# Second layer's experts computed with plain fp32 products in two 64-column halves of the array

## What was changed

It touches only the experts of the second layer (`l == DEPTH - 1`); the first layer's keep their code.

- Each of the six loads of an expert now takes 512 full rows of 4 KB of one matrix: gate in two loads, up in two, down in two. Buffers are released by the products themselves (`s_ng`, `s_nu`, `s_nd`), half a matrix at a time.
- No rounding and no splitting: `high_pieces`, `low_pieces` and `split_xe` are not called. Gate and up are plain fp32 products, as down was.
- The 1024 output columns of each matrix are made as two products of 512 columns with the same 64 tokens as weights: columns 0 to 511 go to partitions 0 to 63 of a bank, columns 512 to 1023 to partitions 64 to 127 of the same bank. The two alternate, call by call.
- The gate is silu(a) = 0.5 a (1 + tanh(a / 2)): one ACT instruction and two DVE instructions, each 128 x 512.
- The hidden activations are turned by four 128 x 128 transposes and copied once.
- The output is stored as 128 x 512 and added to `y_dram` as 128 half rows of 2 KB, with an index list of 128 entries (2 * index + half), made once by DVE and PE after the top 64. POOL copies one more index column for each gather.
- PE's order is gate(e), turn_hs(e-1), turn_xe(e+1), down(e-1), up(e); PSUM banks alternate between experts.

```diff
+        xeT_n = [at(136 + 2 * s, [KC, CAP_X]) for s in range(2)]
+        sg_n = [at(140 + 2 * s, [512]) for s in range(2)]
+        hsT_n = [at(144 + 2 * s, [4, 2, CAP_X]) for s in range(2)]
+        y_n = [at(148 + 2 * s, [512]) for s in range(2)]
...
                 def load_unit(e, part, slot):
-                    if part < 4:
+                    if l == DEPTH - 1:
+                        half = part % 2
+                        src = (wg, wu, wd)[part // 2][e, :, 4 * half:4 * half + 4, :]
+                        dst = unit[slot].rearrange("p (c n) -> p c n", n=D)
+                    elif part < 4:
...
+                for e in range(1, NE if l == DEPTH - 1 else 0):
+                    for half in range(2):
+                        sp.wait_ge(s_ng, 2 * (e - 1) + half + 1)
+                        load_unit(e, half, SLOT[half])
+                    if e >= 2:
+                        for half in range(2):
+                            sp.wait_ge(s_nd, 2 * (e - 2) + half + 1)
+                            load_unit(e - 1, 4 + half, SLOT[4 + half])
+                    for half in range(2):
+                        sp.wait_ge(s_nu, 2 * (e - 1) + half + 1)
+                        load_unit(e, 2 + half, SLOT[2 + half])
...
+                def gather_n(e):
+                    pool.tensor_copy(idc_n[:, e % 4:e % 4 + 1], idxT_n[:, e:e + 1]).then_inc(s_nid, 1)
+                    pool.tensor_copy(idc[0:M, e % 4:e % 4 + 1], idxT[0:M, e:e + 1]).then_inc(s_idc, 1)
...
+                for e in range(NE if l == DEPTH - 1 else 0):
+                    if e + 2 < NE:
+                        gather_n(e + 2)
+                    pool.wait_ge(s_nid, e + 1)
+                    pool.wait_ge(s_ny, e + 1)
+                    pool.wait_ge(s_sct, 16 * E)
+                    pool.indirect_dma_start(out=y_dram[l].rearrange("t (h n) -> (t h) n", h=2),
+                                            out_offset=bass.IndirectOffsetOnAxis(idc_n[:, e % 4:e % 4 + 1], 0),
+                                            in_=y_n[e % 2], in_offset=None, compute_op=ALU.add).then_inc(s_sct, 16)
...
+                def gate_up_n(e, part):
+                    out, done = pb(2 * part + e % 2), (s_ng, s_nu)[part]
+                    if e >= 2:
+                        pe.wait_ge((s_na, s_nh)[part], e - 1)
+                    for u in range(2):
+                        slot = SLOT[2 * part + u]
+                        pe.wait_ge(s_w[slot], 16 * (NE * l + e + 1))
+                        w = unit[slot].rearrange("p (c n) -> p c n", n=D)
+                        for c in range(4):
+                            for h in range(2):
+                                mm = pe.matmul(out[CAP_X * h:CAP_X * h + CAP_X, :], xeT_n[e % 2][:, 4 * u + c, :],
+                                               w[:, c, 512 * h:512 * h + 512],
+                                               start=(u == 0 and c == 0), stop=(u == 1 and c == 3))
+                        mm.then_inc(done, 1)
...
+                    for e in range(NE):
+                        pe.wait_ge(s_nxc, e + 1)
+                        gate_up_n(e, 0)
+                        if e:
+                            turn_hs_n(e - 1)
+                        if e + 1 < NE:
+                            turn_xe_n(e + 1)
+                        if e:
+                            down_n(e - 1)
+                        gate_up_n(e, 1)
...
+                def tanh_gate_n(e):
+                    act.wait_ge(s_ng, 2 * e + 2)
+                    if e >= 2:
+                        act.wait_ge(s_nht, e - 1)
+                    act.activation(sg_n[e % 2], pb(e % 2), ACT.Tanh, scale=0.5).then_inc(s_nta, 1)
...
+                    for e in range(NE):
+                        tanh_gate_n(e)
+                        if e + 1 < NE:
+                            modulate_xe_n(e + 1)
+                        if e:
+                            store_y_n(e - 1)
...
+                    dve.scalar_tensor_tensor(g, g, 1.0, pb(e % 2), ALU.add, ALU.mult).then_inc(s_na, 1)
...
+                    dve.scalar_tensor_tensor(g, g, 0.5, pb(2 + e % 2), ALU.mult, ALU.mult).then_inc(s_nh, 1)
...
+                    for e in range(NE):
+                        hidden_gate_n(e)
+                        if e:
+                            store_hidden_n(e - 1)
+                        hidden_up_n(e)
```

More of the change, by code:

```diff
@@ L540, in _ @@
                     sp.dma_start(xn_dram[l][P * t:P * t + P, :], fxn[n % 2]).then_inc(s_fst[n % 2], 16)
-                for e in range(NE):
+                for e in range(1, NE if l == DEPTH - 1 else 0):
[9 more added lines that the diff above has]
+                        load_unit(e, 2 + half, SLOT[2 + half])
+                    if e == NE - 1:
+                        for half in range(2):
+                            sp.wait_ge(s_nd, 2 * (e - 1) + half + 1)
+                            load_unit(e, 4 + half, SLOT[4 + half])
+                for e in range(NE if l < DEPTH - 1 else 0):
                     E = NE * l + e
@@ L672, in split_xe @@
                     pool.tensor_tensor(lo, full, hi.bitcast(F32), ALU.subtract).then_inc(s_xs, 1)
[L674 to L677, removed]
+                def gather_n(e):
+                    E = NE * l + e
+                    pool.tensor_copy(idc_n[:, e % 4:e % 4 + 1], idxT_n[:, e:e + 1]).then_inc(s_nid, 1)
+                    pool.tensor_copy(idc[0:M, e % 4:e % 4 + 1], idxT[0:M, e:e + 1]).then_inc(s_idc, 1)
+                    pool.wait_ge(s_idc, E + 1)
+                    if e >= 2:
+                        pool.wait_ge(s_nxt, e - 1)
+                    pool.indirect_dma_start(out=xe[e % 2][0:M], out_offset=None, in_=xn_dram[l],
+                                            in_offset=bass.IndirectOffsetOnAxis(idc[0:M, e % 4:e % 4 + 1], 0)
+                                            ).then_inc(s_g[e % 2], 16)
+                if l == DEPTH - 1:
+                    gather_n(0)
+                    gather_n(1)
+                else:
+                    gather(0)
+                    gather(1)
+                    split_xe(0)
+                for e in range(NE if l == DEPTH - 1 else 0):
+                    E = NE * l + e
+                    if e + 2 < NE:
[6 more added lines that the diff above has]
+                                            in_=y_n[e % 2], in_offset=None, compute_op=ALU.add).then_inc(s_sct, 16)
+                for e in range(NE if l < DEPTH - 1 else 0):
                     E = NE * l + e
@@ L974, in down, with turn_xe_n @@
                     mm.then_inc(s_wf, 1)
-                turn_xe(0)
-                for e in range(NE):
+                def turn_xe_n(e):
+                    E = NE * l + e
+                    pe.wait_ge(s_g[e % 2], 16 * (E // 2 + 1))
+                    if e:
+                        pe.wait_ge(s_nxc, e)
+                    for c in range(KC):
+                        mm = pe.transpose(pb(6)[:, CAP_X * c:CAP_X * c + CAP_X], xe[e % 2][0:CAP_X, P * c:P * c + P],
+                                          ident[0:CAP_X, 0:CAP_X])
+                    mm.then_inc(s_nxt, 1)
@@ new lines, in turn_hs_n, with down_n @@
+                def turn_hs_n(e):
+                    pe.wait_ge(s_nh, e + 1)
+                    if e:
+                        pe.wait_ge(s_nhc, e)
+                    for j in range(4):
+                        mm = pe.transpose(pb(7)[:, P * j:P * j + P], sg_n[e % 2][:, P * j:P * j + P], ident[:])
+                    mm.then_inc(s_nht, 1)
+                def down_n(e):
+                    out = pb(4 + e % 2)
+                    pe.wait_ge(s_nhc, e + 1)
+                    if e >= 2:
+                        pe.wait_ge(s_ny, e - 1)
+                    for u in range(2):
+                        slot = SLOT[4 + u]
+                        pe.wait_ge(s_w[slot], 16 * (NE * l + e + 1))
+                        w = unit[slot].rearrange("p (c n) -> p c n", n=D)
+                        for c in range(4):
+                            for h in range(2):
+                                mm = pe.matmul(out[CAP_X * h:CAP_X * h + CAP_X, :], hsT_n[e % 2][:, c, u, :],
+                                               w[:, c, 512 * h:512 * h + 512],
+                                               start=(u == 0 and c == 0), stop=(u == 1 and c == 3))
+                        mm.then_inc(s_nd, 1)
@@ new lines, in _ @@
+                if l == DEPTH - 1:
+                    turn_xe_n(0)
+                    for e in range(NE):
[8 more added lines that the diff above has]
+                        gate_up_n(e, 1)
+                    turn_hs_n(NE - 1)
+                    down_n(NE - 1)
+                else:
+                    turn_xe(0)
@@ L990, in _ @@
                     down(e, 0)
-                turn_hs(NE - 1, 1)
-                down(NE - 1, 1)
-                pe.wait_ge(s_hsc, 2 * NE * (l + 1))
+                if l < DEPTH - 1:
+                    turn_hs(NE - 1, 1)
+                    down(NE - 1, 1)
```

(4 more changed lines are left out.)

88 lines of the change are left out of this document (79 added, 9 removed).

## What the kernel has to compute

```python
def expert_choice_ffn(h, w_router, w_gate, w_up, w_down):
    aff = jax.nn.softmax(jnp.einsum('btd,de->bte', h, w_router).astype(jnp.float32), axis=-1)
    g, idx = lax.top_k(jnp.swapaxes(aff, 1, 2), cap)
    xe = jax.vmap(lambda hb, ib: hb[ib])(h, idx)
    a = jnp.einsum('becd,edf->becf', xe, w_gate)
    u = jnp.einsum('becd,edf->becf', xe, w_up)
    y = jnp.einsum('becf,efd->becd', jax.nn.silu(a) * u, w_down) * g[..., None].astype(h.dtype)
    return jax.vmap(lambda yb, ib: jnp.zeros((T, D), yb.dtype).at[ib.reshape(-1)].add(yb.reshape(-1, D)))(y, idx)
```

## Where the time went without the edit

| | us |
|---|---|
| median of 3 runs | 2790.18 |
| lowest and highest | 2782.98, 2791.01 |
| span of the profiled execution, first to last instruction | 2786.7 |
| PE busy in it | 2494.8 (90%) |
| DVE, ACT, POOL busy | 1798.3, 1205.5, 293.8 |
| bytes moved by DMA | 534.74 MB, mean 192 GB/s |

### Its profile

One profiled execution on the slowest core, in us unless ns is written; L12 is line 12 of the kernel. 1 busy time (PEld: TensorE's weight loads), 2 busy tenths in 40 slices (PEclk: granted clock), 3 DMA queues, 4 the chain that ended last, 5 costly groups with the idle time before them and its releaser, 6 DMA issues.

```text
span 2786.7 us, 28893 instructions
## 1 busy us (share of the span) xinstructions
PE 2494.8 (90%) x10367; PEld 1484.9 (53%) x10367; DVE 1798.3 (65%) x2962; ACT 1205.5 (43%) x2121; POOL 293.8 (11%) x349
## 2 busy tenths in 40 slices
PE   8899979998958999999997699799894999999996
PEld 1255467887535555555554444688743444444442
DVE  1278567776356777777775232677626877878875
ACT  0012156554226555555553221555423555555552
POOL 0000011000112111111110100000011011110110
PEclk9999988998978999999999799899896999999998
DMA  7955330001137998998997200300025899999993
GB/s 275 340 181 159 82 81 1 1 1 50 72 119 247 318 332 304 318 321 315 323 319 266 52 0 0 81 1 1 25 101 184 322 345 335 339 339 339 349 334 104
DMA packets 257908, 534.74 MB, mean 192 GB/s; under 512 B 24854, under 2 KB 57798, under 8 KB 257768
## 3 DMA queue, kind: packets, MB, share of 16 engines
q1 hardware_dynamic: 251624, 511.93, 52.4%
q0 software_dynamic: 6144, 20.98, 3.1%
HBM read 505.87 MB, written 27.00 MB: 191 GB/s over the span
## 4 chain that ended last, share of the span: by engine, by line
PE 74%; DVE 12%; ACT 7%; issue 4%; SPq 1%; DMA 1%; POOL 0%; POOLq 0%; ACTq 0%; DVEq 0%
PE ps L972 16%; PE ps L791 13%; PE ps L948 7%; PE ps L950 7%; PE ps L949 7%; PE ps L893 5%; PE ps L851 5%; PE ps L828 4%; ACT arena L1176 4%; DVE w_l L1593 3%; PE ps L842 3%; PE ps L730 2%; DVE nmx L1456 2%; PE ps L819 1%; ACT arena L1210 1%
## 5 line engine op out<-in xcount | busy, mean ns | idle before, releaser
L1593 DVE TENSOR_TENSOR w_l<-arena,w_h 128x1024 fp32r<-128x1024 f32 x512 | 657.6, 1305 | 284.9 <-ACT w_h L1198 275.5
L1198 ACT ACTIVATE w_h<-arena 128x1024 fp32r<-128x1024 f32 x512 | 533.1, 1067 | 421.9 <-PE ps L950 384.5
L948 PE MATMUL ps<-w_h,xeT_h 128*96 128x512 f32 (+1 forms) x1024 | 428.0, 418 | 64.3 <-DVE w_l L1593 53.3
L972 PE MATMUL ps<-arena 128*96 128x512 f32 (+1 forms) x1024 | 451.5, 594 | 1.4 <-DVE arena L1613 1.4
L950 PE MATMUL ps<-w_h,xeT_l 128*96 128x512 f32 (+1 forms) x1024 | 412.3, 403 | 0.0
L949 PE MATMUL ps<-w_l,xeT_h 128*96 128x512 f32 (+1 forms) x1024 | 411.3, 402 | 0.0
L791 PE MATMUL ps<-arena 128*128 128x512 f32 (+1 forms) x960 | 396.8, 572 | 7.2 <-issue 4.1
L972 PEld LDWEIGHTS ps<-arena 128*96 128x96 f32 (+1 forms) x1024 | 150.8, 150 | 269.0 <-issue 264.6
L791 PEld LDWEIGHTS ps<-arena 128*128 128x128 f32 x960 | 182.6, 193 | 198.7 <-issue 191.4
L948 PEld LDWEIGHTS ps<-w_h,xeT_h 128*96 128x96 f32 (+1 forms) x1024 | 156.5, 153 | 170.2 <-issue 65.6
L1105 ACT ACTIVATE arena<-ps,nmx 128x768 f32<-128x768 f32 (+3 forms) x200 | 158.2, 791 | 182.6 <-DVE nmx L1460 137.7
(11 more groups left out here) (171 smaller groups left out, 2469.2 us busy)
## 6 DMA issues: line engine op xcount, KB each, us to landing
arena<-in_w_gate SPq DMA_DIRECT2D x64, 2048.0 KB, 13.9
arena<-in_w_up SPq DMA_DIRECT2D x64, 2048.0 KB, 11.0
arena<-in_w_down SPq DMA_DIRECT2D x64, 2048.0 KB, 9.5
arena<-in_w_ada SPq DMA_DIRECT2D x12, 2048.0 KB, 10.1
arena<-in_w_ada SPq DMA_DIRECT2D x48, 512.0 KB, 3.8
arena<-in_w_in SPq DMA_DIRECT2D x10, 2048.0 KB, 15.4
arena<-in_w_out SPq DMA_DIRECT2D x16, 512.0 KB, 5.9
y<-arena SPq DMA_DIRECT2D x10, 512.0 KB, 5.3
```

Source lines behind the costliest of these rows:

```text
L948: pe.matmul(out, hi, wh, start=(c == 0), stop=False)
L972: mm = pe.matmul(pb(4 + h)[0:M, :], hsT[:, 4 * half + c, 0:M], w[:, c, 512 * h:512 * h + 512], start=(half == 0 and c == 0), stop=(half == ...
L1198: act.activation(w_hi[piece % PIECES].rearrange("p c n -> p (c n)"), unit[SLOT[part]][:, D * (q % 4):D * (q % 4) + D], ACT.Copy).then_inc( ...
L1593: dve.tensor_tensor(lo, unit[SLOT[part]][:, D * (q % 4):D * (q % 4) + D], hi.bitcast(F32), ALU.subtract).then_inc(s_lo, 1)
```

## A guess before measuring

PE bounds the kernel, DMA a close second; then loads bind. Stream starts at 2141, 15 experts x 33.7 us, last buffer 3.5 + 0.3, end 30.2: span 2680.5, or 2684 us against the median; range 2655 to 2720.

## Timing with the edit

| | before | changed |
|---|---|---|
| median | 2787.54 us | 2676.69 us |
| lowest and highest | 2782.98, 2791.01 | 2671.6, 2681.51 |
| span of the profiled execution | 2786.7 us | 2673.7 us |

A forecast was written before the change was run, and what follows sets the result against it.

The forecast's parts named there:

- PE was the bound, and the loads would be: Second layer's experts: PE busy 38.36 of 38.60 us before; after the change loads set 33.7 us an expert.
- The two halves overlap in full: Products on the two 64-column halves run side by side: 21.1 us an expert for 48 calls, against 42.1 without overlap.
- the rival that I had at 44.5 and 2882: Column halves run one after the other: PE takes 44.5 us an expert, kernel 2882 us; chance 0.14.
- The weight loads do not get in the way: PE's weight loads, 0.137 us each, run beside streaming products and add no time to the paired calls.
- the rival of 36.6 us: Halves overlap but each record waits for its 0.137 us weight load: 36.6 us an expert, 2755 us; chance 0.05.
- PE 23.5 us an expert: PE's work for one expert: products 21.1, transposes 1.4 and an idle wait of 1.0 us.
- the bubble: PE idle ahead of `down(e-1)`, waiting for the copy of the turned activations: 0.7 to 1.2 us, taken as 1.0.
- ACT, DVE and POOL: Other engines' work for each expert: ACT 3.8, DVE about 2.0, POOL 4 us; none can be a bound.
- 4 KB rows at 410 GB/s: Weight loads in 4 KB rows move at 410 GB/s: 12.58 MB in 30.7 us an expert; 2 KB rows had 387 GB/s.
- Gather and scatter 3.0 us: DMA time the pair takes from the weight loads in each expert: 3.0 us, from 2.8 read in a six-microsecond window.
- The queue stays full: Weight load queue: five buffers behind the one in use are loaded or queued, 25 us of DMA; no gap counted.
- The clock: Rival: PE's clock falls between loads and stays half-way, some 36 us an expert, 2746 us; chance 0.03.

The follow-up runs named there:

- Experiment 2: Changed kernel with all calls of the second layer's experts writing to partitions 0 to 63, so on one column half: 2866.15 us, ratio 1.0274.
- Experiment 1: Changed kernel with each half matrix's four calls of columns 0 to 511 before its four of columns 512 to 1023: 2676.28 us, ratio 0.9591.
- Experiment 3: Kernel without weight loads for experts 1 to 15, all eight calls of one column half before the other's: 2739.83 us, against 2533.89 us with halves alternating.
- experiment 5: Changed kernel with each 2 MB load of the second layer's experts, except expert 0's, made as two loads of 2 KB rows: 2702.66 us, ratio 0.9686.
- experiment 6: Changed kernel without the second layer's scatter: 2654.65 us; then also without its gathers but the first two: 2638.23 us.

## Afterwards

### Why the prediction held, point by point

- **PE was the bound, and the loads would be.** Right: DMA's share is 1.03 and its rate 393 to 395 GB/s where it had 337, and PE waits for weights for 104 us.
- **The two halves overlap in full.** Right in size: 0.43 us a call, where I had 0.878 / 2. Experiment 2 shows that it is the cause, and its 43.4 us an expert and 2866 us answer the rival that I had at 44.5 and 2882. The reason that I gave was only half of it. I argued that strict order would allow the overlap; for calls that alternate it would, but the order between the halves is not strict (experiments 1 and 3).
- **The weight loads do not get in the way.** Right: two of them lie in the same 0.14 us, beside running products. The rule of the Trainium skill ("TensorE: Matmul & The Clock Gate", Part 3, The mechanism), by which weight loads overlap with running products only on different row groups, stood behind the rival of 36.6 us; here all calls use all 128 rows and an expert takes 22.84 us of PE. The same section says that products start and end strictly in program order. Experiment 3 shows otherwise for products on different columns: they overtake three records.
- **PE 23.5 us an expert.** Measured 22.84: four wide transposes take 0.66 us and the bubble is 0.8, where I had 0.7 and 1.0, and a call costs 0.43 and not 0.44.
- **ACT, DVE and POOL.** Right: 3.76, 1.98 and 2.8 us an expert, where I had 3.8, 2.0 and 4. ACT's ten records are the eight modulations, Tanh and the store, and Tanh takes 0.6 us; if a table was loaded for it, nothing in the stage shows a cost, since the bubble ahead of `down` is 0.8 us in all.
- **4 KB rows at 410 GB/s.** Right: 409 to 410, and experiment 5 gives the 1.8 us that I had between the two lengths. The 358 GB/s of "SBUF — State Buffer" in the Trainium skill, by which the kernel would have taken 2750 us, is not the limit of this run, which holds 409 GB/s.
- **Gather and scatter 3.0 us.** Mis-sized: 2.5 (experiment 6). This is the largest error of the sum. I read 2.8 from a window of six microseconds and added 0.2 for the shorter rows of the scatter; 15 x 0.4 us of the period (33.3 for 33.7) are 6 of the 7 us by which the forecast was too high.
- **The queue stays full.** Right: no slice is near zero (the lowest in the expert shown is 250 GB/s), where the kernel before had 38 and 15 GB/s once in an expert.
- **Start.** First product 2132.05 (2133.1), first load 2138.26 (2139.5), each from its own profile.
- **End.** 30.1 us (30.2). The scatter of 128 half rows did not lengthen it.
- **The clock.** It does fall, as the rival wanted: the mean of an expert is 0.90 to 0.95, where it was 1.00. It is at 0.51 in 2236 to 2243, after PE had waited 4.03 us for weights:

```profile
2236.93 10.06 PE L1067 MATMUL ps<-arena 128*64 128x512 f32 x32 [4.03 <-DMA arena<-in_w_gate]
...
2270.26 8.76 PE L1067 MATMUL ps<-arena 128*64 128x512 f32 x32 [4.21 <-DMA arena<-in_w_gate]
```

  The 32 records of a gate take 10.06 and 8.76 us there; as many take 7.09 at the full clock (`down` from 2158.19). It costs nothing, since PE then works on without waits, the loads stay at 411 GB/s meanwhile, and 10 us an expert are slack. Experiment 1 bears this out: in an expert where its PE, busier, kept 1.00 (2251.99 to 2285.01), the loads still set the pace, and the time is the same 2676 us. In experiment 2, with PE always busy, the clock is 1.00 too.

### What to carry to other kernels

Two plain fp32 products with 64 tokens each, on the two column halves of the array, run in the time of one. The gain where PE is the bound goes only as far as the next bound: here PE's time for an expert fell by 16 us (38.6 to 22.8), and the expert's by 5.3 (38.6 to 33.3), since the loads were close behind. So read the second bound's idle slices and its rate by row length before you count a gain, and fill the queue's idle stretch ahead of the stage.

### What the hardware showed that I had not expected

- Products on different column halves overtake each other by three records and no more: 12 steps of 0.43 us for 16 records in experiment 3. Blocks of eight records, in turn, still overlap for the most part (25.2 us of PE an expert instead of 22.8).
- The gather of 64 rows costs the stream of loads more (1.4 us) than the scatter that adds 128 half rows (1.1 us), with the scatter left out first.
- A 2 MB load started just ahead of a gather of 64 rows delays the gather's landing by 3.7 us.
